# Encoder layer on one core: the low half of the transposed attention probabilities formed ahead of the mask of a later unit on VectorE

**Trace summary.** How to read it: one execution, slowest core, us unless ns; L and a number is a source line. 1 busy time by engine, 2 the same in 40 slices (tenths; PEclk the granted TensorE clock), 3 DMA queues, 4 the chain that set the end, 5 groups by cost and what they waited for, 6 DMA issues and landing times.

```text
span 2107.6 us, 29924 instructions
## 1 busy us (share of the span) xinstructions
PE 2074.3 (98%) x10076; PEld 1724.0 (82%) x10076; DVE 1303.0 (62%) x1693; ACT 1111.2 (53%) x1685; POOL 492.1 (23%) x659
## 2 busy tenths in 40 slices
PE   9999999999999999999999999999999999999998
PEld 8878888888788888897788888757888888888886
DVE  6664233465654233456653434369999999988995
ACT  5563332344662332345633232238888888877884
POOL 4253011210442011203510102002212213432321
PEclk9999999999999999999999999999999999999999
DMA  8213323443114322452122225497998789999892
GB/s 237 86 46 114 99 80 97 138 176 100 61 41 132 100 81 81 175 175 70 41 90 91 80 80 183 168 354 270 373 383 307 240 314 334 381 381 357 291 350 65
DMA packets 108880, 380.47 MB, mean 181 GB/s; under 512 B 13538, under 2 KB 19859, under 8 KB 83188
## 3 DMA queue, kind: packets, MB, share of 16 engines
q1 hardware_dynamic: 91812, 335.64, 43.9%
q0 software_dynamic: 16976, 43.61, 7.7%
HBM read 403.83 MB, written 34.60 MB: 208 GB/s over the span
## 4 chain that ended last, share of the span: by engine, by line
PE 85%; DMA 4%; DVE 3%; issue 2%; POOL 2%; ACT 2%; POOLq 0%; SPq 0%; DVEq 0%; ACTq 0%
PE main L574 10%; PE main L576 10%; PE main L575 10%; PE main L555 6%; PE main L557 6%; PE main L556 6%; DMA held_wu<-w_up_e 3%; PE main L2115 3%; PE main L2113 3%; PE main L2114 3%; PE main L2101 3%; PE main L2100 3%; PE main L2099 3%; PE aux L2099 3%; PE aux L2101 3%; PE aux L2100 3%
## 5 line engine op out<-in xcount | busy, mean ns | idle before, releaser
L1051 DVE TENSOR_TENSOR w_lo<-raw,w_hi 128x1024 fp32r<-128x1024 f32 (+1 forms) x216 | 250.6, 1181 | 272.1 <-ACT w_hi L786 271.9
L786 ACT ACTIVATE w_hi<-raw 128x1024 fp32r<-128x1024 f32 (+1 forms) x216 | 211.6, 1005 | 143.2 <-PE main L576 73.6
L574 PE MATMUL main<-e_g_hi,w_hi 128*128 128x512 f32 x576 | 235.4, 409 | 1.8 <-DVE qT_lo L1313 1.8
L576 PE MATMUL main<-e_g_hi,w_lo 128*128 128x512 f32 x576 | 225.9, 392 | 0.0
L575 PE MATMUL main<-e_g_lo,w_hi 128*128 128x512 f32 x576 | 225.4, 391 | 0.0
L2259 DVE TENSOR_TENSOR e_d_lo<-held_wd,e_d_hi 128x2048 fp32r<-128x2048 f32 x76 | 173.7, 2288 | 54.7 <-ACT e_d_hi L2185 54.6
L555 PE MATMUL main<-w_hi,e_g_hi 128*128 128x512 f32 (+1 forms) x560 | 203.3, 363 | 0.6 <-DVE e_g_lo L1065 0.6
L557 PE MATMUL main<-w_hi,e_g_lo 128*128 128x512 f32 (+1 forms) x560 | 200.0, 357 | 0.0
L556 PE MATMUL main<-w_lo,e_g_hi 128*128 128x512 f32 (+1 forms) x560 | 199.8, 357 | 0.0
L2259 DVE TENSOR_TENSOR e_u_lo<-held_wu,e_u_hi 128x2048 fp32r<-128x2048 f32 x76 | 173.4, 2284 | 13.2 <-ACT e_u_hi L2185 13.2
L2259 DVE TENSOR_TENSOR e_g_lo<-held_wg,e_g_hi 128x2048 fp32r<-128x2048 f32 x76 | 173.6, 2284 | 4.0 <-ACT e_g_hi L2185 3.9
(11 more groups left out here) (390 smaller groups left out, 4766.7 us busy)
## 6 DMA issues: line engine op xcount, KB each, us to landing
held_wg<-w_gate_e SPq DMA_DIRECT2D x78, 1024.0 KB
held_wu<-w_up_e SPq DMA_DIRECT2D x78, 1024.0 KB
held_wd<-w_down_e SPq DMA_DIRECT2D x76, 1024.0 KB
raw<-w_in SPq DMA_DIRECT2D x120, 512.0 KB, 3.8
raw<-w_proj_b SPq DMA_DIRECT2D x24, 512.0 KB, 3.7
raw<-w_proj_a SPq DMA_DIRECT2D x24, 512.0 KB, 3.9
raw<-w_out SPq DMA_DIRECT2D x24, 512.0 KB, 4.8
raw<-w_in SPq DMA_DIRECT2D x24, 256.0 KB, 4.5
```

The source lines that it names most:

```text
L574: pe.matmul(out, hi[:, k, :], tokens(mov_hi, k), start=(k == 0), stop=False)
L576: mm = pe.matmul(out, lo[:, k, :], tokens(mov_hi, k), start=False, stop=(k == KT - 1))
L786: act.activation(hi, buf, ACT.Copy).then_inc(w_hi_done, 1)
L1051: dve.tensor_tensor(lo, buf, hi.bitcast(F32), ALU.subtract).then_inc(w_split, 1)
```

**Timings so far.**

- median of 3 runs: 2109.77 us (2107.93 to 2109.78)
- profiled execution: 2109.77 us, span 2107.6 us
- granted TensorE clock, mean: 0.998
- PE busy: 2074.3 us, 98%
- DVE busy: 1303.0 us, 62%
- ACT busy: 1111.2 us, 53%
- POOL busy: 492.1 us, 23%
- chain that ended last: PE 85%, DMA 4%, DVE 3%, ACT 2%, POOL 2%
- weight split w_hi on ACT, L786: 216 of mean 1005 ns

**Task.**

```
s = einsum('bqgrd,bkgd->bgrqk', q, k) * scale
s = where(|k - q| <= 128 and in range, s, -1e30)
p = softmax(concat([s, sink]))[..., :-1]
o = einsum('bgrqk,bkgd->bqgrd', p, v)
```

**Modification.** In VectorE's `attend(g, s)` the block that forms pT_lo of unit s-4 stands ahead of the block for mask and maximum of unit s instead of behind it. Waits, operands and semaphores are the same.

```diff
         def attend(g, s):
 
+            if 0 <= s - 4 < NU:
+                u = s - 4
+                i, n, r = unit(u)
+                w = len(chunks(g, n))
+                dve.wait_ge(pt_hi_done, NU * g + u + 1)
+                dve.tensor_tensor(pT_lo[:, 0:w, r, :], pt_bank[u % 2][:, 0:w * P].rearrange("p (c q) -> p c q", c=w),
+                                  pT_hi[:, 0:w, r, :].bitcast(F32), ALU.subtract).then_inc(pt_ready, 1)
             if s < NU:
                 i, n, r = unit(s)
                 h = REP * (i // GT) + r
@@
                 dve.wait_ge(s_masked, NU * g + s + 1)
                 dve.tensor_scalar(st[:, 1:2], st[:, 0:1], nrsq[:, s:s + 1], nsink[:, h:h + 1],
                                   ALU.mult, ALU.min).then_inc(negm_ready, 1)
-            if 0 <= s - 4 < NU:
-                u = s - 4
-                i, n, r = unit(u)
-                w = len(chunks(g, n))
-                dve.wait_ge(pt_hi_done, NU * g + u + 1)
-                dve.tensor_tensor(pT_lo[:, 0:w, r, :], pt_bank[u % 2][:, 0:w * P].rearrange("p (c q) -> p c q", c=w),
-                                  pT_hi[:, 0:w, r, :].bitcast(F32), ALU.subtract).then_inc(pt_ready, 1)
             if s == 2:
```

**Predicted.** TensorE, busy 98% of the span, was the bound, so its waits add to the time. About 3.0 us against 2.55 over 84 slots gave 38 us, less about 2 us slack: 2146 us, range 2120 to 2168.

**After the run.** The edit cost 2.5% of the run time.

The kernel after took 2162.93 us (median of 6 runs, 2161.24 to 2165.43), the kernel before 2109.78 us beside it (6 runs): 53.2 us more, a ratio of 1.0251 with a 95% interval of 1.0239 to 1.0265. Slower, as forecast; the predicted 2146 us was 17 us short, inside the range of 2120 to 2168 us.

What follows compares the result with a forecast made beforehand.

Steps and rivals of the forecast that it cites:

- the pace of the ring: Attention stretches: mask, exp, pT_hi, pT_lo form one serial circle per slot, about 3.0 us against 2.55; slower 0.90.
- the moved instruction itself is not the cost: VectorE in attention: nothing is added or removed, pT_lo only moves ahead; the cost is a new dependence.
- The parts of the ring: Start to start: mask-exp 0.91 us, exp-next ScalarE operation 0.89, pT_hi-pT_lo 0.51, pT_lo-next VectorE operation 0.47; 2.78 us.
- The size of the whole: All three attention stretches: 84 x 0.45 = 38 us more, less about 2 us of slack.
- The count of 84 slots: Some 28 slots in each of three token groups were to run at the new serial pace.
- their mean length: Per affected attention slot, all work included: about 3.0 us against 2.55 us before.
- ScalarE's other work: oT_hi (0.48 us every fourth slot), weight splits (about 1.0 us), gate and q copies: 0.3 to 0.5 us per slot.
- units with two key chunks: A third of the attention units, estimated 0.4 us shorter each.
- The 2 us that were taken off for slack: At the start of each token group: a slot's slack, about 2 us, subtracted from the 38 us.
- The other side: Attention: if VectorE and ScalarE keep up with TensorE, early pT_lo removes most idle time; about 2100 us; faster 0.06.
- The 14.2 us: TensorE's values matmuls: idle time behind pT_lo before the change, taken as the most the early pT_lo could gain.

**Why the prediction came out as it did.**

**The cause.** The loss of 53.2 us comes from a dependence that the new order closes, not from the work moved. On VectorE the low half of an earlier unit's transposed probabilities (pT_lo) now stands ahead of the mask. It waits for the high half (pT_hi), which ScalarE runs behind the exponential of the previous slot, which waits for the previous mask. Mask, exponential, pT_hi and pT_lo so form a ring in every slot; 2.77 us without other work, 3.22 us on average in the run, against 2.55 us per slot before (270.1 and 214.1 us over the 84 mask intervals that have a pT_lo; the other nine did not change). TensorE, busy 98% of the span before, then stands behind VectorE: its matmuls waited 40.0 us for pT_lo where they had waited 4.4. With the new VectorE order kept and only the ring opened, by making pT_hi earlier in three slots of four, the kernel took 2099.7 us instead of 2162.9.

**That the slots would run at the pace of the ring: right.** VectorE waited 135.2 us in 91 places for pT_hi, 18.0 us before; its masks waited only 3.7 us for scores, 67.6 us before. The Trainium skill, "Trainium Architecture — The Big Picture", section "Inside one NeuronCore", says that each engine has its own instruction stream and that the engines synchronize only through semaphores; the trace agrees: the mask's scores were ready, and the mask stood behind pT_lo in its engine's stream all the same. Two small ScalarE operations of 0.37 us together, put into the ring, cost 31.0 us; the same two on the kernel before cost 10.2 us.

**That the moved instruction itself is not the cost: right.** An instruction as long as pT_lo, put ahead of the mask of the kernel before in 84 slots without waiting for ScalarE, cost 8.4 us.

**The parts of the ring: right for the bare ring.** From mask to exponential, pT_hi, pT_lo and the next mask the prediction had 2.78 us; the trace after shows 2.77 us.

**The size of the whole: too small, 36 us for 53.2.** The count of 84 slots at the ring's pace was right: the 56.0 us by which the masks took longer lie in these 84 alone. The mis-sized term is their mean length, put at about 3.0 us; it is 3.22, which is 0.67 us over the pace before and not 0.45. By the timeline of the kernel after it is made up of 2.77 us for the bare ring, 0.49 us for ScalarE's other work in it (40.8 us in all; the estimate was 0.3 to 0.5), 0.09 us for ScalarE waiting ahead of pT_hi for values matmuls on TensorE (7.6 us in all; the sum had no term for it), less 0.13 us for units with two key chunks (as estimated). So the mean was short by 0.09 us for the wait, by another 0.09 us for other work at the upper end of its estimate, and by rounding down. The 2 us that were taken off for slack do not show in the masks, whose first three intervals kept their length; elsewhere the span became 4.8 us shorter, and what made it so was not tested.

**The other side, that an early pT_lo alone would bring about 2100 us: its mechanism holds once the ring is gone.** The 14.2 us that the prediction took for this gain count waits twice: TensorE's weight loads idled 10.0 us for pT_lo ahead of the values matmuls, and the matmuls 4.2 us inside the same waits, so 4 to 10 us were to be had. With the new order and the ring opened, 1.3 us of this were left, all in weight loads, and the kernel took 2099.7 us, 0.5% under the kernel before (ratio 0.9933 to 0.9966). How much of that the earlier pT_hi would bring without the new VectorE order was not run.

**What to carry to other kernels.**

Before an instruction is moved ahead of another in an engine's stream, follow its wait back through the other engines' streams: if it comes back to the engine's own previous step, the start-to-start times around that circle are the new pace if they add up to more than the old one. Work that stands in the circle lengthens it, however long its engine idles elsewhere in the circle; work beside it need not: a 1.22 us operation on VectorE, started at 592.74 us beside ScalarE's exponential, ended with 1.27 us to spare before pT_lo began. Here 2.77 us plus what stood between, 3.22 us on average, replaced a pace of 2.55 us. Where the early position is wanted, make its producer earlier too; here that turned a loss of 53.2 us into a gain of 9.4 us (2109.12 to 2099.73).

**What was not expected of the hardware.**

TensorE's granted clock fell twice in the attention stretches of the kernel after. Three windows of 2 us around the first fall, TensorE alone (busy us and instructions, granted clock, DMA share, GB/s):

```profile
596.00:598.00 2.00, 0.64 (x4) 1.00 0.45 170
598.00:600.00 2.00, 2.00 (x6) 0.50 0.00 0
600.00:602.00 2.00, 2.00 (x10) 0.65 0.00 0
```

The engine was busy 0.64 of 2 us, and in the next stretch ran at 0.50, the 1.2 GHz level; from 602 us on the clock is 1.00 again. In stretches of 10 us the clock of the second and third group fell to 0.90 and 0.93, and to 0.94 and 0.89, where the kernel before shows 1.00 in every such stretch of both groups; the first group kept 1.00 in both kernels. That is 10 x (0.10 + 0.07 + 0.06 + 0.11) = 3.4 us of TensorE's time at most; how much of it reached the end of the span was not separated. It goes with the ring: with the ring opened every such stretch of the masks shows 1.00, and with the two small operations added to the ring some show less in all three groups, down to 0.74.
